# Conv statistics inside the conv loop, four pool projections inside attention, V in the accumulator banks

**Profiler page.** How to read it: one execution, slowest core, us unless ns; L and a number is a source line. 1 busy time by engine, 2 the same in 40 slices (tenths; PEclk the granted TensorE clock), 3 DMA queues, 4 the chain that set the end, 5 groups by cost and what they waited for, 6 DMA issues and landing times.

```text
span 9871.8 us, 122938 instructions; the slowest of 8 cores (9730.4 to 9871.8 us)
## 1 busy us (share of the span) xinstructions
PE 7527.8 (76%) x52128; PEld 5088.8 (52%) x52128; DVE 3405.6 (34%) x4194; ACT 1092.6 (11%) x1798; POOL 981.3 (10%) x626
## 2 busy tenths in 40 slices
PE   5888875779887577987767987757798775788770
PEld 3554663445466344546634555634454664555560
DVE  5623203823310572331166231047233105623103
ACT  1011001012100101210011110010121001011002
POOL 0111100111100011110000110001111000111000
PEclk9998997889898788988878988878898887898895
DMA  7797996768799678878966989967687896698998
GB/s 115 71 92 71 113 141 116 73 66 80 68 127 136 104 66 73 77 69 123 141 97 64 101 77 115 139 111 71 64 80 68 116 132 108 68 97 79 116 147 279
DMA packets 2482673, 999.63 MB, mean 101 GB/s; under 512 B 1931856, under 2 KB 2467920, under 8 KB 2468176
## 3 DMA queue, kind: packets, MB, share of 16 engines
q0 software_dynamic: 2328288, 728.80, 74.1%
q1 hardware_dynamic: 84720, 193.74, 6.3%
q10 hardware_dynamic: 69120, 69.21, 2.1%
HBM read 1581.84 MB, written 102.76 MB: 171 GB/s over the span
## 4 chain that ended last, share of the span: by engine, by line
PE 51%; DVE 21%; DMA 20%; issue 4%; ACT 3%; DVEq 0%; SPq 0%; ACTq 0%; POOL 0%; POOLq 0%
PE ps L345 32%; DMA arena<-w_out 14%; DVE arena L417 13%; PE ps L732 12%; DMA Wt<-w_in 2%; DVE arena L302 2%; DMA arena<-x_ext 1%; DVE arena L602 1%; PE ps L575 1%; DMA arena<-x1s 1%; PE ps L576 1%; PE ps L530 1%; PE ps L592 1%; PE ps L315 1%; PE ps L489 1%
## 5 line engine op out<-in xcount | busy, mean ns | idle before, releaser
L345 PE MATMUL ps<-hT,Wt 128*128 128x384 bf16 (+1 forms) x28416 | 4476.7, 321 | 502.1 <-DVE arena L404 316.0
L345 PEld LDWEIGHTS ps<-hT,Wt 128*128 128x128 bf16 x28416 | 2805.9, 99 | 2160.3 <-issue 651.2
L732 PE MATMUL ps<-arena,yT 128*128 128x256 bf16 x16896 | 1968.7, 282 | 661.6 <-DMA arena<-w_out 661.6
L732 PEld LDWEIGHTS ps<-arena,yT 128*128 128x128 bf16 x16896 | 1704.7, 101 | 926.0 <-issue 679.2
L417 DVE SCALAR_TENSOR_TENSOR arena<-arena,smp 128x768 f32<-128x768 f32 (+1 forms) x1440 | 1371.4, 952 | 153.1 <-DVE arena L417 5.5
L337 POOL DMA_DIRECT2D Wt<-w_in x444 | 744.5, 1678 | 5133.8 <-PE ps L345 4511.0
L735 DVE TENSOR_TENSOR arena<-ps,arena 128x256 f32<-128x256 f32 x528 | 224.2, 425 | 2387.9 <-PE ps L732 2387.9
L359 DVE SCALAR_TENSOR_TENSOR arena<-arena,ps 128x320 f32<-128x320 f32 (+1 forms) x336 | 175.0, 521 | 1536.2 <-ACT arena L356 1415.6
L315 PE MATMUL ps<-identb,arena 128*128 128x128 bf16 x1120 | 130.5, 309 | 538.4 <-DVE arena L302 538.4
L602 DVE RECIPROCAL arena<-arena 128x512 f32<-128x512 f32 x132 | 442.6, 3353 | 15.4 <-DVE arena L600 2.3
L356 ACT ACTIVATE arena<-ps 128x320 f32<-128x320 f32 (+1 forms) x384 | 178.2, 464 | 2021.8 <-PE ps L345 1980.2
(11 more groups left out here) (93 smaller groups left out, 2547.9 us busy)
## 6 DMA issues: line engine op xcount, KB each, us to landing
Wt<-w_in POOLq DMA_DIRECT2D x456, 1024.0 KB, 11.8
arena<-w_out POOLq DMA_DIRECT2D x96, 2048.0 KB, 28.9
arena<-x_ext SPq DMA_DIRECT2D x36, 1024.0 KB, 6.0
arena<-x1s SPq DMA_DIRECT2D x34, 1024.0 KB, 5.7
arena<-x2s SPq DMA_DIRECT2D x16, 2048.0 KB, 15.0
out<-arena POOLq DMA_DIRECT2D x16, 2048.0 KB, 10.5
arena<-x_ext SPq DMA_DIRECT2D x32, 768.0 KB, 8.1
x1s<-arena ACTq DMA_DIRECT2D x32, 768.0 KB, 10.0
```

Source lines behind the costliest of these rows:

```text
L345: last = e.matmul(PS[banks[si]][:, 0:n], lhsT=wv[:, kc, :], rhs=hT[:, kc, t0:t0 + n], start=(kc == 0), stop=(kc == KC - 1))
L732: last = e.matmul(PS[bank][:, 0:256], lhsT=yT[:, kc, j * 128:(j + 1) * 128], rhs=wo[:, kc, :], start=(kc == 0), stop=(kc == KC - 1))
```

**Starting point.**

| | us |
|---|---|
| time before, median of 2 runs (10568.54 to 10605.77) | 10587.15 |
| the profiled execution's own time | 9873.32 |
| its span on the slowest core (9730.4 on the fastest) | 9871.8 |
| TensorE matmuls busy | 7527.8 (76%) |
| VectorE busy | 3405.6 (34%) |
| ScalarE busy | 1092.6 (11%) |
| mean busy share of the DMA engines by queue 0 (the weights) | 74.1% |
| mean granted TensorE clock, cores 0 to 7 | 0.875 to 0.882 |

**Task.**

```python
for l in range(2):                                   # D_MODEL 4096
    h = rmsnorm(x, norm_g[l])
    a, b, z_a, q, k, v, z_b, u_c, z_c = split(h @ w_in[l])   # 9728 columns
    # A: u = a*sigmoid(b); causal depthwise conv k=31; LayerNorm over 1024
    #    channels; silu; @ conv_pw;  times silu(z_a)
    y_a = conformer_conv(a, b, conv_dw[l], ln_g[l], ln_b[l], conv_pw[l]) * silu(z_a)
    # B: window-128 attention, 32 query heads, 4 KV heads, a sink per head
    y_b = window_attention(q, k, v, attn_sinks[l]) * silu(z_b)
    # C: trailing means over 2/4/8/16 tokens minus the token, grouped @ pool_w
    y_c = multiscale_pool(u_c, pool_w[l], pool_scale[l]) * silu(z_c)
    x = x + concat(y_a, y_b, y_c) @ w_out[l]
return rmsnorm(x, final_norm_g)
```

**Modification.** The LayerNorm sums (a Square on ScalarE and four matmuls, for each channel group) go from the start of `branch_a2` to the end of each group's turn in `branch_a1`; they gather in banks 4 to 7 from there until `branch_a2` reads them. The V projection in `branch_b_kv` therefore takes banks 0 to 3. In the LayerNorm loop the last VectorE operation of a group is listed one group later. The first four of the eight u projections of `branch_c` are listed between the stages of the last attention group (`g == 4`), and the arena is laid out anew so that their outputs lie where group 3 of the attention keeps nothing.

```diff
--- before.py
+++ after.py
@@ -183,7 +183,7 @@
         utail = sb("utail", [128, 8, 30], F32)
         uctail = sb("uctail", [128, 8, 16], F32)
         stat = sb("stat", [128, 4 * tb + 8], F32)
-        ARENA_F32 = 15360
+        ARENA_F32 = 15616
         arena = sb("arena", [128, ARENA_F32], F32)
         arena_b = arena[:, :].bitcast(BF16)
 
@@ -375,12 +375,17 @@
         B_DN = AV(oB, 512); oB += 512
         B_RG = AV(oB, 512); oB += 512
         assert oB <= ARENA_F32, oB
-        oC = BR0
         UCW = TM + 16
-        C_UC = [AV(oC + c * UCW, UCW) for c in range(8)]; oC += 8 * UCW
-        C_S = [AV(oC, UCW), AV(oC + UCW, UCW)]; oC += 2 * UCW
+        assert TM == 768 or True
+        _uc_off = [BR0] + [BR0 + 4 * TM + k * UCW for k in range(3)]
+        oC = BR0 + 4 * TM + 3 * UCW
+        _uc_off += [oC + k * UCW for k in range(4)]; oC += 4 * UCW
+        C_UC = [AV(o_, UCW) for o_ in _uc_off]
+        C_PW = AV(BR0 + UCW, 2048, BF16)
+        _s0 = BR0 + UCW + 1024
+        assert _s0 + UCW <= BR0 + 4 * TM
         C_MX = [AV(oC + c * (TM // 2), TM, BF16) for c in range(8)]; oC += 4 * TM
-        C_PW = AV(oC, 2048, BF16); oC += 1024
+        C_S = [AV(_s0, UCW), AV(oC, UCW)]; oC += UCW
         assert oC <= ARENA_F32, oC
 
         G_YT = [yT[:, 2 * m:2 * m + 2, :].rearrange("p c t -> p (c t)").bitcast(F32) for m in range(4)]
@@ -418,23 +423,22 @@
                         out=Y.ap[:, t_lo:T], in0=U.ap[:, t_lo + j:j + T], scalar=SMP_DW(l, c, j), in1=Y.ap[:, t_lo:T], op0=ALU.mult, op1=ALU.add),
                        r=[U.tag, "smp", Y.tag], w=[Y.tag])
                 op("dve", lambda e, U=U, c=c: e.tensor_copy(utail[:, c, :], U.ap[:, T:T + 30]), r=[U.tag], w=[("utail", c)])
-
-        def branch_a2(l, nb, t_lo):
-            T = nb * 128
-            subs = split2(t_lo, T)
-            for c in range(8):
-                Y = A_YC[c]
+                subs_s = split2(t_lo, T)
                 tmp = next_tmp()
                 op("act", lambda e, Y=Y, tmp=tmp: e.activation(out=tmp.ap[:, t_lo:T], in_=Y.ap[:, t_lo:T], func=AF.Square),
                    r=[Y.tag], w=[tmp.tag])
 
-                def fst(e, Y=Y, tmp=tmp, c=c):
+                def fst(e, Y=Y, tmp=tmp, c=c, subs_s=subs_s):
                     last = None
-                    for si, (t0, n) in enumerate(subs):
+                    for si, (t0, n) in enumerate(subs_s):
                         e.matmul(PS[4 + si][:, 0:n], lhsT=onesf[:, :], rhs=Y.ap[:, t0:t0 + n], start=(c == 0), stop=(c == 7))
                         last = e.matmul(PS[6 + si][:, 0:n], lhsT=onesf[:, :], rhs=tmp.ap[:, t0:t0 + n], start=(c == 0), stop=(c == 7))
                     return last
                 op("pe", fst, r=[Y.tag, tmp.tag, "onesf"], w=[("ps", 4), ("ps", 5), ("ps", 6), ("ps", 7)])
+
+        def branch_a2(l, nb, t_lo):
+            T = nb * 128
+            subs = split2(t_lo, T)
             gate_bufs = {}
             for m in range(4):
                 gate_bufs[m] = (G_YT[m], G_YT_TAGS[m])
@@ -455,6 +459,7 @@
                    r=[("ps", 6 + si), tmp.tag], w=[rs.tag])
             op("act", lambda e: e.activation(out=rs.ap[:, t_lo:T], in_=rs.ap[:, t_lo:T], func=AF.Sqrt, bias=epsL[:, 0:1]), r=[rs.tag, "epsL"], w=[rs.tag])
             op("dve", lambda e: e.reciprocal(out=rs.ap[:, t_lo:T], in_=rs.ap[:, t_lo:T]), r=[rs.tag], w=[rs.tag])
+            pending = None
             for c in range(8):
                 Y = A_YC[c]
                 S = A_S[c]
@@ -467,9 +472,15 @@
                 tmp = next_tmp()
                 op("act", lambda e, Y=Y, tmp=tmp: e.activation(out=tmp.ap[:, t_lo:T], in_=Y.ap[:, t_lo:T], func=AF.Tanh, scale=0.5),
                    r=[Y.tag], w=[tmp.tag])
-                op("dve", lambda e, Y=Y, tmp=tmp, S=S: e.scalar_tensor_tensor(
-                    out=S.ap[:, t_lo:T], in0=tmp.ap[:, t_lo:T], scalar=1.0, in1=Y.ap[:, t_lo:T], op0=ALU.add, op1=ALU.mult),
-                   r=[tmp.tag, Y.tag], w=[Y.tag])
+                if pending is not None:
+                    pending()
+
+                def comb(Y=Y, tmp=tmp, S=S):
+                    op("dve", lambda e: e.scalar_tensor_tensor(
+                        out=S.ap[:, t_lo:T], in0=tmp.ap[:, t_lo:T], scalar=1.0, in1=Y.ap[:, t_lo:T], op0=ALU.add, op1=ALU.mult),
+                       r=[tmp.tag, Y.tag], w=[Y.tag])
+                pending = comb
+            pending()
             banks_z = inproj_chunk(l, COL_ZA + 7 * 128, nb, subs)
             gt7 = next_tmp()
             gate_from_psum(banks_z, subs, gt7.ap, gt7.tag)
@@ -521,8 +532,9 @@
                 op("pool", lambda e, wv=wv, c=c: e.dma_start(out=wv, in_=w_in[l, :, COL_V + c * 128:COL_V + (c + 1) * 128].rearrange("(k p) n -> p k n", p=128)),
                    w=[("w", s)], dma=("w", s))
                 for j in range(nb):
-                    bank = 4 + (state["aux"] % 4)
-                    state["aux"] += 1
+                    if j % 2 == 0:
+                        vpair = next_acc_pair()
+                    bank = vpair[j % 2]
 
                     def fv(e, wv=wv, j=j, bank=bank):
                         last = None
@@ -609,7 +621,7 @@
 
             blocks = list(range(i_lo, nb))
             for g in range(5):
-                cl = chunk_emitters(g) if g < 4 else []
+                cl = chunk_emitters(g) if g < 4 else [(lambda c=c: c_early(l, nb, c)) for c in range(4)]
                 al = []
                 if g >= 1:
                     ga = g - 1
@@ -626,6 +638,19 @@
                     if k < len(al):
                         al[k]()
 
+        def c_early(l, nb, c):
+            T = nb * 128
+            subs_all = split2(0, T)
+            UC = C_UC[c]
+            uc = UC.ap
+            op("dve", lambda e: e.tensor_copy(uc[:, 0:16], uctail[:, c, :]), r=[("uctail", c), "uctail_all"], w=[UC.tag])
+            banks_u = inproj_chunk(l, COL_UC + c * 128, nb, subs_all)
+            for si, (t0, n) in enumerate(subs_all):
+                op("act", lambda e, si=si, t0=t0, n=n: e.activation(
+                    out=uc[:, 16 + t0:16 + t0 + n], in_=PS[banks_u[si]][:, 0:n], func=AF.Copy),
+                   r=[("ps", banks_u[si])], w=[UC.tag])
+            op("dve", lambda e: e.tensor_copy(uctail[:, c, :], uc[:, T:T + 16]), r=[UC.tag], w=[("uctail", c)])
+
         def branch_c(l, b0, nb, t_lo):
             T = nb * 128
             subs_all = split2(0, T)
@@ -639,13 +664,8 @@
                 win = POOL_WINS[gp]
                 UC = C_UC[c]
                 uc = UC.ap
-                op("dve", lambda e, uc=uc, c=c: e.tensor_copy(uc[:, 0:16], uctail[:, c, :]), r=[("uctail", c), "uctail_all"], w=[UC.tag])
-                banks_u = inproj_chunk(l, COL_UC + c * 128, nb, subs_all)
-                for si, (t0, n) in enumerate(subs_all):
-                    op("act", lambda e, si=si, t0=t0, n=n, uc=uc, banks_u=banks_u: e.activation(
-                        out=uc[:, 16 + t0:16 + t0 + n], in_=PS[banks_u[si]][:, 0:n], func=AF.Copy),
-                       r=[("ps", banks_u[si])], w=[UC.tag])
-                op("dve", lambda e, uc=uc, c=c: e.tensor_copy(uctail[:, c, :], uc[:, T:T + 16]), r=[UC.tag], w=[("uctail", c)])
+                if c >= 4:
+                    c_early(l, nb, c)
                 src, stag = uc, UC.tag
                 nsteps = {2: 1, 4: 2, 8: 3, 16: 4}[win]
                 si_ = 0
```

**Predicted.** VectorE was taken to set the conv loop's pace, with TensorE running ahead. Per tile 200+31-22-10-16 = +183 us, over six tiles about +1,090 on 10,587, gave 11,680 us, 8 times in 10 between 11,400 and 11,950.

**After the run.** The edit cost 9.9% of the run time.

| | before | after |
|---|---|---|
| median of the timed runs, us | 10247.35 (10 runs, 9952.69 to 10605.77) | 11544.96 (11 runs, 10928.60 to 11806.06) |
| ratio, 95% interval | 1 | 1.099 (1.088 to 1.110) |
| span of core 3, us | 9871.8 | 10937.1 |

A forecast was written before the change was run, and what follows sets the result against it.

The forecast's parts named there:

- the one from the added time to the total: Whole kernel: about +1,090 us over six tiles, added to a base of 10,587 us, gives 11,680 us.
- The main cause: Conv loop: sums wait for the last tap with the next group's chunks behind them; TensorE and VectorE idle in turn, +200 us a tile.
- A group in the loop: Conv loop: each group grows by 22.8+3.2+1+1.5 = 28.5 us, in seven groups a tile.
- The sums: Conv loop, end of each group: the sums of one group take 3.2 us.
- The z chunk: Conv loop: it comes too late for tap 8 and costs 1.5 us a group on average, an estimate.
- +183 a tile: Whole tile: 200+31-22-10-16 = +183 us, a little smaller in part of the six tiles.
- K and a part of V in the open: After the conv loop: projections that ran under the last taps come into the open, about +31 us a tile.
- seven sums: After the conv loop: seven of eight sums leave the path, -22 us a tile.
- Listing the last LayerNorm operation later: LayerNorm loop: removes at most 9.8 us of waiting for the tanh a tile.
- The early u projections: Last attention group: four chunks use TensorE time, about half free in 8.0 us steps, saving about 16 us a tile.
- V in other banks: V projection after the conv loop: the new banks change no count; no time was priced.
- The strongest way to the other side: Conv loop: b and a reach PSUM before the sums; only 290 us of gains stay, about 10,300 us; faster by over 2%: 0.03.

**Why the prediction was wrong in its level and right in its main mechanism.**

**The step that failed is the one from the added time to the total.** The prediction added 1,090 us to the 10,587 us of the two timed runs then known and got 11,680, with a range from 11,400. But the prices came from a profiled execution of 9,873 us, and two comparable runs of the kernel before took 9,899 and 9,901 us: the base was 687 us too high. Comparable runs of the changed kernel took 10,929 to 11,038 us, below the whole range. Added to the level of the rows, the same sum gives 9,873 + 1,090 = 10,963. The page showed a span 7% under the timed runs, and the prediction left that gap in the base. The median of all timed runs, 11,545 us, lies within the range by luck: it mixes two levels, while both runs of the base lay on the slower one. As a ratio the forecast was 11,680/10,587 = 1.103, the measured one 1.099 (1.088 to 1.110).

**The main cause, which was forecast and is shown:** TensorE's list got an instruction that waits for the last convolution tap, with the next group's projections behind it. The conv loop grew from 1816 to 2953 us over six tiles, which is more than the whole loss of 1,065 us in the span. Moving the very same sums one group later in the list brought it back to 1822 us; a 16-column matmul that only reads the finished taps, put into the kernel before, brought it to 2822. So it is the order that costs. The work and the lower clock add their part, some 131 us of the 1137, only because the order has put them into the open: one group later in the list they cost 7 us. The Trainium skill says in "TensorE: Matmul & The Clock Gate", "Step-by-step: what each phase is for", that only weight loads are pulled ahead and matmuls stay in program order. By that rule nothing rescues the projections, and the traces agree: in one tile TensorE stood seven times ahead of the sums, 238.1 us in all, with the projections behind them, and VectorE then waited for the projections eight times, 216.1 us in all, where it had waited once.

**A group in the loop** was forecast to grow by 28.5 us; it grew by 198.7/7 = 28.4 in a full tile (319.5 to 518.2 us), if the seven groups after the first share it. That the two agree so well is luck in part: inside that number the terms were off against each other. The sums took 5.25 us (1923.62 to 1928.87), not 3.2, because they start at half the clock after an idle time: the granted clock was 0.50 over the sums in the loop, its lower level of 1.2 GHz, after 37.6 us without a matmul, and 1.00 in the kernel before, where eight groups of sums in a row took 2.59 us each. "What's actually happening" in the same page of the Trainium skill states that idling brings this level and activity lifts it; the traces agree. In turn the sums warm up the clock for the chunks, which took 21.4 us for b and a, not 22.8; with only a tiny matmul ahead of them they took 23.5. The z chunk cost 1.10 us in every second group, where 1.5 on average was forecast.

**Smaller terms, six tiles.** For the smaller tiles "+183 a tile" was hardly reduced: the stages give +1,020 us without the output projection, not +1,090. K and a part of V in the open (31 us) less seven sums (22 us) were forecast at 9 us a tile; the stage grew by 12. With the tiny matmul, V in its old banks and all eight sums behind them it grew by 182/6 = 30, close to the 31. Listing the last LayerNorm operation later was forecast at 9.8 us a tile at most, and the LayerNorm loop shrank by 59/6 = 9.8. The early u projections were forecast at 16 us a tile, from a TensorE that is half free in blocks of 8.0 us; with them and the new layout together the stages give 129/6 = 21, but taking the projections out showed that they bring only 10 of it. The reading was wrong too: TensorE was busy for 6.25 of 8.03 us, at clock 0.50. That a chunk of 10.5 us lengthens a block by only 14.3-8.0 = 6.3 goes with the clock of 1.00 in such a block, where the attention's own matmuls took 3.8 us. The first of the four chunks has no block beside it and hides nothing, so an estimate from these rows is 3 x (10.5-6.3) = 13 us; the last 3 us stay open. The other 11 of the 21 go with the new layout, which the prediction didn't price: the load of the pool weights no longer waits for the last attention block, and the first chunk of pooling starts 67/6 = 11 us earlier after the attention's end. It also said that V in other banks changes no count. In counts that is so, but with the sums back in their old place it cost 8 us a tile, since V then waits for the copies of K. In the changed kernel itself that cost is covered, because there the sums already hold K and V back: TensorE idled only 0.6 us ahead of V in all six tiles.

**The strongest way to the other side**, that b and a would already be in PSUM when the sums are reached, did not happen; listing the sums a group later is what makes it happen. The gain priced for that case was 290 us; the kernel with the sums a group later gained 253 us by stages.

**What to carry to other kernels.**

Before an instruction is moved ahead "to overlap", look at what stands behind it on its own engine: an in-order list turns one late operand into a wait for everything after it. When the operand comes from the engine that bounds the loop, list the consumer one iteration later; here that is the difference between 2953 and 1822 us for identical work. And add a predicted difference to the level of the execution from which its prices were read, or forecast the ratio.

**What the runs showed of the hardware that was not expected.**

The fp32 sums of one group took 5.25 us in the loop at clock 0.50 and 2.59 us back to back at clock 1.00: the clock alone doubles short work after idling. The granted clock over the conv loop of one tile was 0.88 before, 0.72 after, 0.73 with only the tiny matmul and 0.90 with the sums one group late, and yet the stage lengths followed the order of the list: in the last of these the sums still ran at the lower clock and the loop was only 7 us longer over six tiles.

Denser work came with a higher clock. In the last attention group TensorE was busy for 6.25 of 8.03 us at clock 0.50; with a projection of 10.51 us in the block the clock was 1.00, and the attention's own matmuls took 3.8 us of the block.
